# w_in loaded in five transfers of 512 columns instead of eight transfers of 128 rows

### What is the reference?

```python
mod = c_act @ ada_w[l] + ada_b[l]
shift1, scale1, gate1, shift2, scale2, gate2 = [m[:, None, :] for m in jnp.split(mod, 6, axis=-1)]
h = x * (1.0 + scale1) + shift1
proj = h @ w_in[l]                        # 1024 x 2560: q 0, k 512, v 1024, u 1536, s 2048 (512 columns each)
attn_out = _diff_attention(proj[..., :o1], proj[..., o1:o2], proj[..., o2:o3], lam, lam_init, subln_g[l], cos, sin)
sgu_out = _spatial_gating(jax.nn.gelu(proj[..., o3:], approximate=False), sgu_ln_g[l], sgu_ln_b[l], sgu_w[l], sgu_b[l])
mix = jnp.concatenate([attn_out, sgu_out], axis=-1) @ w_o[l]
x = _layernorm(ALPHA * x + gate1 * mix, ln1_g[l], ln1_b[l])
h2 = x * (1.0 + scale2) + shift2
ffn = _swiglu(h2, w_gate[l], w_up[l], w_down[l])
x = _layernorm(ALPHA * x + gate2 * ffn, ln2_g[l], ln2_b[l])
```

### What does the change do?

`w_in` arrives in five transfers instead of eight. Each holds 512 columns of all 1,024 rows, in the order u, q, k, v, s, and has a semaphore of its own. The first product of u waits for the transfer of u; q, k, v and s of the first 128 tokens each wait for their own. The products and their order are unchanged.

```diff
                 for kc in range(8):
                     mm = pe.matmul(bank[:, :], w_in[:, kc, 1536 + j * 128:1536 + (j + 1) * 128], hT[:, kc, :],
                                    start=(kc == 0), stop=(kc == 7))
-                    if gb == 0 and j == 0:
-                        mm._wait_ge(sem("win%d" % kc), 16)
+                    if gb == 0 and j == 0 and kc == 0:
+                        mm._wait_ge(sem("win3"), 16)
                 up(mm, "proj", g)
 
         def a2b_mm(gb, tt):
             for kind, col0 in (("q", 0), ("k", 512), ("v", 1024), ("s", 2048)):
                 g = (kind, gb, tt, 0)
                 bank = bank_of_proj(g)
+                if gb == 0 and tt == 0:
+                    pe.wait_ge(sem("win%d" % (col0 // 512)), 16)
                 for kc in range(8):
...
         up(pool.memset(V[:, 0:8, :, 128:130], 1.0), "vone", 0)
-        for kc in range(8):
-            up(pool.dma_start(out=w_in[:, kc, :], in_=win_d[kc * 128:(kc + 1) * 128, :], max_dma_last_dim=4096),
-               "win%d" % kc, None, 16)
+        for blk in (3, 0, 1, 2, 4):
+            up(pool.dma_start(out=w_in[:, :, blk * 512:(blk + 1) * 512],
+                              in_=win_d[:, blk * 512:(blk + 1) * 512].rearrange("(kc p) n -> p kc n", p=128)),
+               "win%d" % blk, None, 16)
```

### What does the profiler show before the change?

How to read it: one execution, slowest core, us unless ns; L and a number is a source line. 1 busy time by engine, 2 the same in 40 slices (tenths; PEclk the granted TensorE clock), 3 DMA queues, 4 the chain that set the end, 5 groups by cost and what they waited for, 6 DMA issues and landing times.

```text
span 2060.3 us, 28487 instructions; the slowest of 8 cores (2049.3 to 2060.3 us)
## 1 busy us (share of the span) xinstructions
PE 1822.9 (88%) x10344; PEld 899.6 (44%) x10344; DVE 964.8 (47%) x1955; ACT 638.0 (31%) x965; POOL 223.3 (11%) x211
## 2 busy tenths in 40 slices
PE   3397988889888788889877999999999999999998
PEld 1244444454444444354443444444444444444443
DVE  0144646557356666747346252443526253342625
ACT  0125154472753435373651111111111111111110
POOL 1210301101001111101312000000001000000101
PEclk7596989999999899999988999999999999999999
DMA  8972811112011111101897621120302011120201
GB/s 144 186 92 39 145 52 62 62 36 88 2 52 72 52 72 52 73 1 73 133 128 143 128 83 41 52 72 11 113 2 97 25 62 62 37 86 11 93 1 62
DMA packets 87384, 144.03 MB, mean 70 GB/s; under 512 B 21953, under 2 KB 57795, under 8 KB 87250
## 3 DMA queue, kind: packets, MB, share of 16 engines
q1 hardware_dynamic: 30978, 104.98, 15.0%
q0 software_dynamic: 56272, 37.23, 14.1%
HBM read 145.86 MB, written 33.55 MB: 87 GB/s over the span
## 4 chain that ended last, share of the span: by engine, by line
PE 70%; DVE 11%; ACT 6%; issue 5%; DMA 4%; POOL 3%; another core or an unknown queue 0%; DVEq 0%; ACTq 0%; SPq 0%; POOLq 0%
PE pair L592 15%; PE pair L597 15%; PE bank L609 15%; PE bank L506 5%; PE pair L438 5%; ACT P L729 5%; PE pair L413 3%; PE pair L484 3%; PE pair L427 3%; DMA w_in_sb<-w_in 2%; DMA kT<-ada_w 2%; POOL small L1119 2%; PE bank L399 1%; DVE small L879 1%; PE bank L559 1%
## 5 line engine op out<-in xcount | busy, mean ns | idle before, releaser
L592 PE MATMUL pair<-h2T,wg_sb 128*128 128x512 bf16 x1408 | 334.3, 380 | 5.2 <-DVE ytmp L869 5.2
L597 PE MATMUL pair<-h2T,wu_sb 128*128 128x512 bf16 x1408 | 333.9, 380 | 0.0
L1041 DVE TENSOR_TENSOR gT<-pair,sg 128x512 bf16<-128x512 f32 x176 | 121.0, 691 | 441.8 <-PE pair L597 441.8
L609 PE MATMUL bank<-wd_sb,gT 128*128 128x512 bf16 x1408 | 308.6, 379 | 0.0
L729 ACT ACTIVATE P<-pair 128x1024 bf16<-128x1024 f32 (+1 forms) x320 | 277.0, 895 | 84.3 <-PE pair L489 45.6
L774 ACT ACTIVATE sg<-pair 128x512 f32<-128x512 f32 x176 | 105.1, 597 | 559.0 <-PE pair L592 559.0
L506 PE MATMUL bank<-V,P 128*128 128x129 bf16 x2176 | 192.4, 231 | 52.3 <-ACT P L729 43.8
L438 PE MATMUL pair<-w_in_sb,hT 128*128 128x512 bf16 x1024 | 226.1, 379 | 3.8 <-DVE rtmp L909 3.8
L592 PEld LDWEIGHTS pair<-h2T,wg_sb 128*128 128x128 bf16 x1408 | 138.0, 98 | 172.5 <-issue 7.3
L597 PEld LDWEIGHTS pair<-h2T,wu_sb 128*128 128x128 bf16 x1408 | 138.2, 98 | 167.4 <-issue 2.2
L609 PEld LDWEIGHTS bank<-wd_sb,gT 128*128 128x128 bf16 x1408 | 137.8, 98 | 159.8
(11 more groups left out here) (126 smaller groups left out, 1652.8 us busy)
## 6 DMA issues: line engine op xcount, KB each, us to landing
xbuf<-x SPq DMA_DIRECT2D x64, 512.0 KB, 5.6
y<-xbuf SPq DMA_DIRECT2D x32, 512.0 KB, 2.7
xt<-y SPq DMA_DIRECT2D x32, 512.0 KB, 4.9
xr<-y SPq DMA_DIRECT2D x32, 512.0 KB, 3.6
y<-xr SPq DMA_DIRECT2D x32, 512.0 KB, 2.7
wg_sb<-w_gate POOLq DMA_DIRECT2D x11, 512.0 KB, 27.5
wu_sb<-w_up POOLq DMA_DIRECT2D x11, 512.0 KB, 30.7
wd_sb<-w_down POOLq DMA_DIRECT2D x11, 512.0 KB, 26.8
```

The source lines that it names most:

```text
L592: mm = pe.matmul(banks[bg][:, :], wg[f // 2][:, kc, (f % 2) * 128:(f % 2 + 1) * 128], h2T[:, kc, :], start=(kc == 0), stop=(kc == 7))
L597: mm = pe.matmul(banks[bu][:, :], wu[f // 2][:, kc, (f % 2) * 128:(f % 2 + 1) * 128], h2T[:, kc, :], start=(kc == 0), stop=(kc == 7))
L609: mm = pe.matmul(banks[bk][:, :], gT[:, f, tt * 128:(tt + 1) * 128], wd[f // 2][:, f % 2, half * 512:(half + 1) * 512], start=(f == 0), st ...
L1041: i = v.tensor_tensor(out=gT[:, f, :], in0=banks[2 * (f % 2) + 1][:, :], in1=sg[f % 2][:], op=ALU.mult)
```

### What were the times without the change?

| what | value |
|---|---|
| time, median of 3 executions | 2061.35 us (2060.23 to 2062.85) |
| time of the profiled execution | 2061.36 us |
| span of its slowest core (core 1) | 2060.3 us |
| spans of its 8 cores | 2049.3 to 2060.3 us |
| TensorE busy | 1822.9 us, 88% |
| DMA queue of the converting loads | 56272 packets, 37.23 MB |
| loads of w_in, issue to landing | 20.6 / 32.3 / 51.2 us (least, median, most) |
| granted TensorE clock, 87 to 104 us | 0.69 |
| granted TensorE clock, 111 to 125 us | 1.00 |

### What was expected?

TensorE works most of the span but waits for w_in; s landing near 108 plus 1.8 and 7.0 us gives 116.8 instead of 124.6. With one or two for the clock, 8 to 9 us saved: 2053 us, range 2047 to 2059.5.

### What happened to the run time?

New time over old: 0.9944, so faster.

| what | before | after |
|---|---|---|
| time, median of 7 executions | 2061.7 us | 2051.56 us |
| ratio, 95% interval | | 0.9944 (0.9933 to 0.9956) |
| span of the slowest core, profiled execution | 2060.3 us (core 1) | 2045.5 us (core 6) |
| packets of the converting queue | 56272 | 57248 |
| MB of the converting queue | 37.23 | 37.23 |

The kernel is faster by 0.56%, about 11.5 us.

A forecast was written before the change was run, and what follows sets the result against it.

The forecast's parts named there:

- TensorE waits for w_in here, and what is saved reaches the end: Products of u: waits of 4.86 and 9.09 us lie on the path; nothing downstream is tied to a fixed time.
- u, q, k and v are there when they are wanted, and TensorE then waits for s alone: Start of w_in products: u done about 95, q, k and v by about 101 us, then a wait for s only.
- The load ends 4.8 us later, since a piece costs nearly the same at either size: w_in load: 5,120 packets in place of 4,096 add 7.6 us less 2.8 us, so s lands near 108, not 103.4.
- The two costs of the prediction, 0.130 and 0.119 us: Time per packet: 0.130 us at the old 1,280 B, 0.119 us at the size of ada_w's pieces, for new 1,024 B ones.
- The simpler reading: w_in load: counted by bytes, the landing of s stays at 103.4 us.
- 8 to 9 us saved: Whole kernel: the saving taken, with one or two microseconds for the clock; 2053 us predicted, faster by over 0.2% at 0.80.
- The sum: End of the w_in products: s near 108, its product 1.8 us, the next 32 7.0 us: 116.8 instead of 124.6.
- its allowance for the clock: TensorE around the wait: one or two microseconds for a clock that falls again in the wait or comes back sooner.
- The load term: w_in load: more packets at nearly the same cost each make s land 4.8 us later.
- Narrow pieces crawl beside other traffic as the last slice did, 2087 us: w_in load: 15.5 us a block, the last at 142, same point near 151, time about 2087 us; slower 0.07.

### Why was the prediction right, and where it missed?

**What made the kernel faster.** TensorE now does 56 products before the last of w_in lands, where it did 7. So 49 products of 0.216 us, 10.6 us of work, moved from behind the landing into the time of the load. Measured as the mean of 8 cores, the first attention scores come 10.8 us earlier, counted from the use of the last early ada_w block, which lies ahead of anything that the change touches, and the kernel is faster by 0.56% (0.9944, 0.9933 to 0.9956), about 11.5 us. Two kernels with the five transfers but later waits show that this is the cause. With u made to wait for all five, the gain was gone (scores 1.4 us later than before). With only u ahead of the rest, 5.1 us of it were left, where 25 products count for 5.4. The load itself ended at the same point in all of these, 39.4 to 39.7 us after that block.

**"TensorE waits for w_in here, and what is saved reaches the end": right.** The wait for rows, 4.86 and 9.09 us inside u, became one of 4.37 us before s. Nothing took the gain back: 10.8 us at the first scores, 11.6 us in the mean core span (2053.1 to 2041.5 us). The 0.8 us between the two are not explained.

**"u, q, k and v are there when they are wanted, and TensorE then waits for s alone": right.** On the profiled core the 56 products run from 82.49 us without a gap, and then comes the one wait.

**"The load ends 4.8 us later, since a piece costs nearly the same at either size": wrong, the mis-sized term.** It ended 0.3 us later (39.7 against 39.4 us). With the old transfers in pieces of 512 columns it ended at 39.2, and with pieces of 256 columns at 41.3 us. A piece's time is not a fixed cost: in stretches with w_in alone it was 1.131 x 19 x 16 / 2520 = 0.136 us for one that lands as 1,280 B, 0.116 us at 1,024 B and 0.067 us at 512 B, so it fell nearly with the bytes. The two costs of the prediction, 0.130 and 0.119 us, came from stretches that other loads shared, the first with 621 packets under 512 B among its 4,821. That is only part of the miss: 5,120 pieces of 0.116 us less 4,096 of 0.136 us, over 16 engines, would still be 2.3 us. Nor is such a product the time of a load, since the packets' times add up to 113% of the engines' time: they overlap. The simpler reading held, bytes over time. The kernel before from 67 to 86 us (core 1), and the changed kernel from 62 to 82 us (core 6):

```profile
DMA packets 2522, 3.14 MB, mean 165 GB/s; under 512 B 67, under 2 KB 2521, under 8 KB 2522
q0 software_dynamic: 2520, 3.14, 113.1%
```

```profile
DMA packets 3151, 3.18 MB, mean 159 GB/s; under 512 B 49, under 2 KB 3150, under 8 KB 3151
```

Nearly the same bytes took nearly the same time. The source is float32, twice the bytes that land, so 331 and 318 GB/s were read. The kernel before shows the same from another side. From 96 to 100 us (core 1) loads of x, float32 at both ends (queue q1), share the engines with the converting queue:

```profile
DMA packets 447, 1.09 MB, mean 273 GB/s; under 512 B 32, under 2 KB 249, under 8 KB 447
q1 hardware_dynamic: 224, 0.81, 57.5%
q0 software_dynamic: 223, 0.28, 50.7%
```

The rate of landing rises from 165 to 273 GB/s, but that of reading, (0.81 + 2 x 0.28) MB in 4 us, is 343 GB/s, near the 331 of before.

The Trainium skill's page "DMA: Bandwidth & Descriptors" (section Specifications) gives a memory limit of about 358 GB/s for each core, and 512 B as the least transfer that runs at line rate. The 318 to 343 GB/s of the traces agree with such a limit, and so does the small cost of pieces that land as 512 B. No run here separates a limit of the memory from one of the DMA engines.

**"8 to 9 us saved": close, and too low; that it came so close is in part luck.** Two terms of the sum missed in opposite directions. The sum set the measured 21.1 us of work behind the landing before, part of it at the lower clock, against 4.8 us of later landing and 8.8 us of work at the full clock after. Without the 4.8 us it would have been 12.3 us. But the 8.8 us were too few, since the granted clock falls after the change too: the 40 products behind the wait for s took 10.21 us on the profiled core, at a granted clock of 0.85, and 10.6 us as the mean of 8 cores. The prediction had named a clock that falls in the wait, but its allowance for the clock raised the saving, from the 7.8 us of the sum to 8 to 9, where the clock took 1.4 to 1.8 us away. The load term was the larger miss, 4.5 us. The measured time lay inside the range, 2047 to 2059.5 us.

**"Narrow pieces crawl beside other traffic as the last slice did, 2087 us": did not happen.** The last slice, 640 KB in 9.7 us, had shared the engines with loads of x. The first blocks of the column transfers arrive ahead of that traffic, and mainly the last shares with it: on core 6 the converting queue moved 0.59 MB from 80 to 84 us, before the loads of x, and 0.25 MB from 88 to 92 us, beside them.

### What carries over to other kernels?

Where an engine starts on a weight that is still loading, cut the load along the axis by which whole results can be finished, not along the summed axis, where every result needs the last slice. In this kernel the gain could be counted: the instructions that stand behind the last landing before, minus those that stand there after, times the time of one (here 49 x 0.216 us). To ask whether another cut slows the load, compare the rate in bytes of stretches with that load alone; times per packet from mixed stretches, or from packets that overlap, mislead. Count stage times from the last event that the change can't touch, as the mean of all cores.

### What had not been expected of the hardware

The load of w_in hardly depended on the size of its pieces. It was complete 39.2 to 39.7 us after the last early ada_w block with pieces that land as 1,024 B or 1,280 B, and after 41.3 us with 512 B, although the number of pieces rose from 4,096 to 10,240.

An idle stretch costs more than itself. After 19.01 us of waiting for all of w_in the granted clock was 0.73 in the 10 us that followed, and 32 products took 9.62 us in place of 7.07; after 4.37 us of waiting it was 0.85, and 40 products took 10.21 us in place of 8.8.
